# Two accumulators instead of one for a 31-tap depthwise convolution on VectorE

### What does this kernel compute?

```python
def conv_mixer(u, buf, w_in, conv_w, conv_b, ln_g, ln_b, w_out):
    z = u @ w_in
    a, b, gate = jnp.split(z, 3, axis=-1)
    c = a * jax.nn.sigmoid(b)
    full = jnp.concatenate([buf.astype(c.dtype), c], axis=1)
    y = lax.conv_general_dilated(
        full, conv_w[:, None, :].astype(c.dtype), window_strides=(1,), padding='VALID',
        dimension_numbers=('NWC', 'WIO', 'NWC'), feature_group_count=D_CONV)
    y = y + conv_b
    y = jax.nn.silu(layer_norm(y, ln_g, ln_b))
    out = (y * jax.nn.silu(gate)) @ w_out
    return out, full[:, -(CONV_WIDTH - 1):]
...
    for layer in range(DEPTH):
        u = rms_norm(h, norm_pre[layer])
        if layer < N_A_LAYERS:
            o, buf = conv_mixer(u, conv_state[layer], w_in_a[layer], conv_w[layer], conv_b[layer],
                                ln_g[layer], ln_b[layer], w_out_a[layer])
...
            o = (attend(q, sinks[j]) * jax.nn.silu(gate)) @ w_out_b[j]
        h = h + rms_norm(o, norm_post[layer])
```

### What was edited?

A second accumulator, `odd_taps`, is placed in SBUF. Tap 1 becomes a `tensor_scalar` that writes it, before the wait for tap 0; then even taps add to `aux1` in PSUM and odd taps to `odd_taps`, each waiting for the tap two places before it and no longer for its neighbour. A closing `tensor_tensor` adds both into `aux1`. On ScalarE, `copy_conv` and `square_conv` become one function, `read_conv`: it stands where `copy_conv` stood, ahead of a weight split and of tap 0, and the square of the prompt positions reads `aux1` in PSUM and not the copy in SBUF.

```diff
--- before.py
+++ after.py
@@ -136,8 +136,8 @@
             return out
 
 
-        (r_a, sig, y_st, y_sq, acc_y, acc_y2, cp, cs_flat, ys, prod) = places(
-            T, T, T, T, T, T, TP + 32, SB * SEG, TS, 4 * SS * CW)
+        (r_a, sig, y_st, y_sq, acc_y, acc_y2, cp, cs_flat, ys, prod, odd_taps) = places(
+            T, T, T, T, T, T, TP + 32, SB * SEG, TS, 4 * SS * CW, TP)
         cs = cs_flat.rearrange("p (b s) -> p b s", b=SB)
 
         s_st = [region(8 * T, T), region(9 * T, T), region(T, T), region(3 * T, T)]
@@ -225,7 +225,6 @@
         conv_ready = sem("conv_ready")
         tap = sem("tap")
         ys_ready = sem("ys_ready")
-        y_copied = sem("y_copied")
         y_ready = sem("y_ready")
         y_added = sem("y_added")
         state_out = sem("state_out")
@@ -748,20 +747,17 @@
             for q in range(NQ):
                 split_w(1, q)
 
-            def copy_conv(j):
+            def read_conv(j):
+
 
                 act.wait_ge(conv_ready, j + 1)
+                act.wait_ge(ys_ready, j + 1)
                 ge(act, y_added, j)
                 ge(act, y_out, 16 * j)
-                act.activation(y_st[:, 0:TP], aux1, ACT.Copy).then_inc(y_copied, 1)
-
-            def square_conv(j):
-
-                act.wait_ge(ys_ready, j + 1)
                 bias = cols[:, bass.ds(C_CB + j, 1)]
+                act.activation(y_st[:, 0:TP], aux1, ACT.Copy)
                 act.activation(y_st[:, TP:T], ys, ACT.Identity, bias=bias)
-                act.wait_ge(y_copied, j + 1)
-                act.activation(y_sq[:, 0:TP], y_st[:, 0:TP], ACT.Square)
+                act.activation(y_sq[:, 0:TP], aux1, ACT.Square)
                 act.activation(y_sq[:, TP:T], ys, ACT.Square, bias=bias).then_inc(y_ready, 1)
                 act.wait_ge(y_ready, j + 1)
                 act.dma_start(y_d[bass.ds(j, 1)].rearrange("o p t -> (o p) t"), y_st).then_inc(y_out, 16)
@@ -771,16 +767,12 @@
                 act.activation(sig, sig, ACT.Sigmoid).then_inc(sig_ready, 1)
                 for q in range(3):
                     split_w(2 * j + 2, q)
-                inner = not (isinstance(j, int) and j == 0)
-                if inner:
-                    copy_conv(j - 1)
+                if not (isinstance(j, int) and j == 0):
+                    read_conv(j - 1)
                 split_w(2 * j + 2, 3)
                 act.wait_ge(z_read, 2 * j + 2)
-                ge(act, y_copied, j)
                 act.activation(aux1, cp[:, 0:TP], ACT.Identity, scale=cols[:, bass.ds(C_CW + j * CW, 1)],
                                bias=cols[:, bass.ds(C_CB + j, 1)]).then_inc(tap0_ready, 1)
-                if inner:
-                    square_conv(j - 1)
                 act.dma_start(scp_t[bass.ds(j, 1)].rearrange("o p s -> (o p) s"), cp[:, TP:TP + HIST]
                               ).then_inc(state_out, 16)
                 act.wait_ge(hist_in, 16 * (j + 1))
@@ -811,8 +803,7 @@
 
             for q in range(3):
                 split_w(N_GATE + 2, q)
-            copy_conv(KT - 1)
-            square_conv(KT - 1)
+            read_conv(KT - 1)
             split_w(N_GATE + 2, 3)
             silu_gate(0, 0)
             root(acc_y2, 2)
@@ -1308,16 +1299,21 @@
                 dve.tensor_tensor(cs[:, :, HIST:SEG], z_odd[:, 2, left:left + TS].rearrange("p (b t) -> p b t", b=SB),
                                   sig[:, TP:T].rearrange("p (b t) -> p b t", b=SB), ALU.mult).then_inc(z_read, 1)
 
+                dve.wait_ge(z_read, 2 * j + 2)
+                dve.tensor_scalar(odd_taps, cp[:, 1:1 + TP], cols[:, bass.ds(C_CW + j * CW + 1, 1)], None,
+                                  ALU.mult).then_inc(tap, 1)
                 dve.wait_ge(tap0_ready, j + 1)
-                for i in range(1, CW):
-                    if i > 1:
-                        dve.wait_ge(tap, (CW - 2) * j + i - 1)
-                    dve.scalar_tensor_tensor(out=aux1, in0=cp[:, i:i + TP],
-                                             scalar=cols[:, bass.ds(C_CW + j * CW + i, 1)], in1=aux1,
-                                             op0=ALU.mult, op1=ALU.add
-                                             ).then_inc(tap if i < CW - 1 else conv_ready, 1)
+                for i in range(2, CW):
+                    if i > 2:
+                        dve.wait_ge(tap, (CW - 1) * j + i - 2)
+                    acc = odd_taps if i % 2 else aux1
+                    dve.scalar_tensor_tensor(out=acc, in0=cp[:, i:i + TP],
+                                             scalar=cols[:, bass.ds(C_CW + j * CW + i, 1)], in1=acc,
+                                             op0=ALU.mult, op1=ALU.add).then_inc(tap, 1)
                     if i == CW // 2 and nxt:
                         read_z(2 * j + 2, z_even, sig, r_a)
+                dve.wait_ge(tap, (CW - 1) * j + CW - 1)
+                dve.tensor_tensor(aux1, aux1, odd_taps, ALU.add).then_inc(conv_ready, 1)
 
             glu(0, True)
             with dve.Fori(1, KT - 1) as j:
```

### What did one profiled run look like?

How to read it: one execution, slowest core, us unless ns; L and a number is a source line. 1 busy time by engine, 2 the same in 40 slices (tenths; PEclk the granted TensorE clock), 3 DMA queues, 4 the chain that set the end, 5 groups by cost and what they waited for, 6 DMA issues and landing times.

```text
span 3320.2 us, 50458 instructions
## 1 busy us (share of the span) xinstructions
PE 3178.2 (96%) x19117; PEld 3062.4 (92%) x19117; DVE 1403.7 (42%) x1729; ACT 855.9 (26%) x1708; POOL 1376.3 (41%) x1153
## 2 busy tenths in 40 slices
PE   6999999999999999999689999999999999899996
PEld 6999999999899999999478998998999899799995
DVE  6888888888411140000822323443234332500043
ACT  5122122212222232121321222222223222422232
POOL 2655665566333343333342332323333233144475
PEclk9999999999999999999899999999999999899998
DMA  5212221212222252222732112111111111433386
GB/s 161 58 53 70 59 62 55 70 56 62 87 88 92 89 176 72 64 71 85 252 113 63 38 48 54 38 38 53 49 38 45 48 38 48 138 96 93 95 291 226
DMA packets 171677, 284.87 MB, mean 86 GB/s; under 512 B 62008, under 2 KB 72504, under 8 KB 171576
## 3 DMA queue, kind: packets, MB, share of 16 engines
q1 hardware_dynamic: 127328, 222.48, 21.8%
q10 hardware_dynamic: 41912, 52.32, 4.4%
q0 software_dynamic: 2352, 8.88, 0.7%
HBM read 218.44 MB, written 67.15 MB: 86 GB/s over the span
## 4 chain that ended last, share of the span: by engine, by line
PE 76%; DVE 7%; issue 6%; POOL 4%; DMA 4%; ACT 2%; SPq 0%; ACTq 0%; POOLq 0%; DVEq 0%
PE z_odd L513 12%; PE z_odd L514 11%; PE z_odd L516 11%; PE z_even L513 11%; PE z_even L514 11%; PE z_even L516 11%; PE aux L610 4%; POOL w_lo L1022 3%; DVE aux L1315 2%; PE z_even L628 2%; DMA work<-conv_scratch 2%; PE z_even L630 1%; POOL work L1131 1%; DMA work<-branch_scratch 1%; PE z_even L619 1%
## 5 line engine op out<-in xcount | busy, mean ns | idle before, releaser
L1022 POOL TENSOR_TENSOR w_lo<-w_raw,w_hi 128x512 fp32r<-128x512 f32 x528 | 695.0, 1322 | 1544.7 <-ACT w_hi L731 1544.1
L513 PE MATMUL z_even<-u_hi,w_hi 128*128 128x364 f32 (+1 forms) x2784 | 925.1, 332 | 82.9 <-POOL u_lo L1183 33.4
L513 PE MATMUL z_odd<-u_hi,w_hi 128*128 128x364 f32 (+1 forms) x2784 | 929.9, 334 | 20.3 <-POOL w_lo L1022 20.3
L514 PE MATMUL z_even<-u_lo,w_hi 128*128 128x364 f32 (+1 forms) x2784 | 920.8, 331 | 0.0
L514 PE MATMUL z_odd<-u_lo,w_hi 128*128 128x364 f32 (+1 forms) x2784 | 916.0, 329 | 0.0
L731 ACT ACTIVATE w_hi<-w_raw 128x512 fp32r<-128x512 f32 x528 | 331.4, 630 | 1769.8 <-PE z_even L516 855.2
L1315 DVE SCALAR_TENSOR_TENSOR aux<-work,cols,aux 128x1024 f32<-128x1024 f32 x480 | 618.8, 1289 | 85.8 <-ACT aux L780 25.3
L516 PE MATMUL z_even<-u_hi,w_lo 128*128 128x364 f32 (+1 forms) x2784 | 635.3, 329 | 0.0
L516 PE MATMUL z_odd<-u_hi,w_lo 128*128 128x364 f32 (+1 forms) x2784 | 632.0, 328 | 0.0
L513 PEld LDWEIGHTS z_even<-u_hi,w_hi 128*128 128x128 f32 x2784 | 529.7, 190 | 102.1 <-issue 29.5
L513 PEld LDWEIGHTS z_odd<-u_hi,w_hi 128*128 128x128 f32 x2784 | 525.6, 189 | 54.7 <-issue 42.1
(11 more groups left out here) (145 smaller groups left out, 2296.6 us busy)
## 6 DMA issues: line engine op xcount, KB each, us to landing
w_raw<-in_w SPq DMA_DIRECT2D x528, 256.0 KB, 2.6
work<-in_x SPq DMA_DIRECT2D x32, 544.0 KB, 5.0
work<-branch_scratch SPq DMA_DIRECT2D x31, 544.0 KB, 5.0
conv_scratch<-work ACTq DMA_DIRECT2D x16, 544.0 KB, 2.8
work<-conv_scratch SPq DMA_DIRECT2D x16, 544.0 KB, 3.8
resid_scratch<-work ACTq DMA_DIRECT2D x16, 544.0 KB, 5.4
branch_scratch<-work ACTq DMA_DIRECT2D x16, 512.0 KB, 2.6
branch_scratch<-work POOLq DMA_DIRECT2D x15, 544.0 KB, 3.1
```

Source lines behind the costliest of these rows:

```text
L513: pe.matmul(o, w_hi[:, q, at:at + P], chunk(u_hi[:, k, :], c), start=(i == 0), stop=False)
L514: pe.matmul(o, w_hi[:, q, at:at + P], chunk(u_lo[:, k, :], c), start=False, stop=False)
L1022: pool.tensor_tensor(w_lo[:, q, :], w_raw[:, q, :], w_hi[:, q, :].bitcast(F32), ALU.subtract).then_inc(w_lo_ready, 1)
```

### How fast was the old version?

| what | value |
| --- | --- |
| time, median of 3 | 3325.47 us (3321.82 to 3326.4) |
| profiled execution: time, span | 3321.82 us, 3320.2 us |
| TensorE matmul busy | 3178.2 us, 96% |
| VectorE busy | 1403.7 us, 42% |
| GpSimd busy | 1376.3 us, 41% |
| ScalarE busy | 855.9 us, 26% |
| taps on VectorE (L1315), 480 | 618.8 us, 1289 ns each |

### What was expected?

The prediction took turns between odd SBUF operations and GpSimd to raise the block period from TensorE's 47.5 us to 48.7 us: 1.2 x 14 loop blocks = 17 us, plus about 3 us in the last block, giving 3345 us, range 3322 to 3378.

### Did it help?

Slower: a run takes 1.7% more time than it did.

| | before | after |
| --- | --- | --- |
| time, median | 3324.69 us (3321.82 to 3326.4, 4 runs) | 3380.6 us (3376.69 to 3385.57, 4 runs) |
| profiled execution: span | 3320.2 us | 3378.6 us |

The ratio is 1.0173, 95% interval 1.016 to 1.0186: slower by 55.9 us, in the direction that was forecast, but more than the 20 us forecast and beyond the range's 3378 us.

The account below looks back on a forecast made before the run.

Parts of the forecast that it names:

- TensorE's period, 47.5 us: Convolution loop: TensorE, busy throughout, needs 288 matmuls per channel block and sets 47.5 us; VectorE and GpSimd follow it.
- That VectorE's odd taps and GpSimd exclude each other: Convolution stage: odd taps with two SBUF inputs exclude GpSimd; its 2.5 us product took 3.51 us beside such an operation.
- The period of 48.7 us: Convolution loop: turns of 47 to 48.5 us before any handover, tap 0 about 1.5 us later; period put at 48.7 us.
- GpSimd's 29.2 us: Convolution loop: GpSimd's busy time per channel block, 29.2 us, which must take turns with the odd operations.
- The gain from independent taps: Convolution taps: independent operations of 1024 columns start about 1.19 us apart; dependent taps stood 1.42 us apart in the loop.
- tap 0's delay of 1.5 us: Each convolution block: ScalarE copies and squares before tap 0, making it about 1.5 us later.
- 16 contending operations: Each convolution block: 16 odd operations at 1.1 to 1.2 us must take turns with GpSimd.
- The last block: 3 us of loss forecast: Last convolution block: about 3 us lost, added to the loop's 17 us.
- The way to the other side, 3322 us: Convolution stage: turns interleave so well that the loop stays at 47.5 us; the shorter last block gives 3322 us.
- 4 us were forecast: Last convolution block without interference: from 39.7 us to 35.8 us, 4 us gained once.

### Why was the prediction right in direction and too small?

**The cause.** The changed kernel is 56 us slower because the odd taps of the convolution have two inputs in SBUF and so take turns with GpSimd, and because ScalarE now copies and squares the block before ahead of tap 0, which starts about 2 us later in each block. The two accumulators alone, with ScalarE's old order, cost 35 us (3358.6 us against 3323.8 us), net of what the freed chain gained; ScalarE's new order alone costs 23 us (3346.9 us). With two independent chains kept, but as the two halves of the one PSUM accumulator, and with ScalarE's new order, the loss vanished (3326.2 us): VectorE then had to wait 2.93 us for TensorE in a block of the loop, and ScalarE's copies fell into that wait. With GpSimd's convolution of the sample positions left out, the odd taps' mean fell from 1875 to 1585 ns, and the changed kernel took 3323.7 us.

**TensorE's period, 47.5 us: right for the kernel before.** Its blocks came every 47.57 us. But VectorE was no follower with room to spare. It waited only 0.40 us for TensorE in a block of the loop, so almost anything added to VectorE's chain shows.

**That VectorE's odd taps and GpSimd exclude each other: right.** An odd tap that began with a 2.55 us product of GpSimd took 3.63 us; with GpSimd idle one took 1.27 us, and the 13 of the 224 odd taps that had no GpSimd operation beside them took 1.27 to 1.28 us. Even taps, with one input in PSUM, took 1277 ns on average beside a GpSimd that was busy 102 of 120 us. The Trainium skill states this in "SBUF — State Buffer", section "SBUF: two separate sides": a VectorE operation with two SBUF inputs and a GpSimd operation that reads SBUF share a port pair under an exclusive lock, and the second one blocks for the whole of the first. This trace agrees: 3.63 us is within 0.2 us of 2.55 us plus the odd tap's own 1.27 us. The same page of the Trainium skill, section "Who interferes with whom", says that a VectorE operation with at most one SBUF input, outside its two-port performance modes, which use that pair too, doesn't contend with GpSimd. The even taps, 1271 to 1291 ns in all 240, agree as well.

**The period of 48.7 us: the step that failed.** The prediction added the odd operations to GpSimd's 29.2 us, got 47 to 48.5 us of turns, and took this, with a little for handovers, as the block's period. It measured 51.07 us. The sum of turns bounds the period only from below. The period is the length of VectorE's own chain, which stands still while an odd tap waits, whether or not GpSimd is idle at another time; GpSimd idled 10 us of the block that began at 590.10 us, waiting for the weight part that ScalarE splits only behind its copies. The chain should have been added up term by term. Before it held 47.57 - 0.40 = 47.2 us. Then for that block:

| term | us |
| --- | --- |
| 28 steps of 1.43 us from tap to tap become 27 of 1.19 us | -7.9 |
| the closing add, to the next block's first product | +1.3 |
| first tap later behind ScalarE's copies (4.99 in place of 3.11 us) | +1.9 |
| 14 odd taps stretched, 26.9 us in place of 14 x 1.27 us | +9.1 |
| sum 47.2 + 4.4 | 51.6 |
| measured, 590.10 to 641.55 us | 51.45 |

(One step more, over the reading of the next gate tile, takes about as long in both kernels.) The gain from independent taps, the 1.19 us, came out as forecast, and the stretch was larger than it. The prediction had named tap 0's delay of 1.5 us and given it no price of its own, though with 0.40 us of slack nearly all of it shows; it had also counted 16 contending operations where the block has 14 with two SBUF inputs.

**The last block: 3 us of loss forecast, 4.8 us measured.** From its first product to the end of its taps and add it took 47.5 us (847.24 to 894.76) in place of 42.7 us. So the loop brought 14 x 3.5 = 49 us and the last block 4.8 us, 54 of the 56 us.

**The way to the other side, 3322 us,** needed VectorE's chain to stay within TensorE's period in spite of the turns. That happened only where GpSimd had less to do: without its convolution of the sample positions the same VectorE program took 3323.7 us, with odd taps that were still stretched, to 1585 ns. The shorter last block showed only where GpSimd's running sums were cut as well: 40.2 us in place of 42.7 us, a gain of 2.5 us where 4 us were forecast.

### What carries over to other kernels?

Before an accumulator is split to free a chain, look where the second one lies: with both inputs in SBUF it takes turns with GpSimd, and here that cost more (9.1 us a block, and 1.3 us for the closing add) than the freed chain gained (7.9 us). Where an engine runs just beside the bounding one, add up its chain of one iteration term by term, and read its slack from one iteration in the middle of the loop; the mean wait over all 16 blocks was 1.7 us here, the slack of a block in the loop 0.40 us. Delays add up only beyond that slack: what one engine does late is free while its partner waits for a third.

### What did the runs show of the hardware that was not expected?

Splitting each tap of 1024 columns into two independent halves of 512 in PSUM gained nothing over one dependent chain: 1.32 us for the pair against 1.32 us for a dependent tap of the last block, which stands outside the loop with constant addresses, while independent taps of 1024 columns stood 1.19 us apart. And the 1.43 us of the loop before fell to 1.32 and 1.19 us with looser waits, though these loops, too, compute the taps' addresses anew for each block; why is not shown.

One input in SBUF is not by itself enough to keep an operation out of GpSimd's way. Tap 1, a `tensor_scalar` that reads and writes SBUF, took 0.75 us where GpSimd was idle. With the two accumulators alone, it began beside one of GpSimd's operations in four of the 16 blocks, and there it took 1.04 to 1.75 us.
